# The low halves of the output projection made by GpSimd instead of VectorE

## What was changed

The eight low halves of `out 0` and `out 1` leave VectorE's list and stand in GpSimd's, behind `mix` and ahead of `hnorm`. They have a semaphore of their own, on which TensorE waits for those pieces. All other steps keep their order.

```diff
@@ DVE_STEPS
-    ("br", 0, 0), *low(("out", 0), 0, 1), ("br", 1, 2), ("br", 1, 1), ("gturn", 0), *low(("out", 0), 1, 2), ("br", 1, 0),
-    *low(("out", 1), 0, 1), ("gturn", 1), *low(("out", 1), 1, 2), *low(("out", 0), 2, 4), *low(("out", 1), 2, 4), ("out", 0), ("out", 1), ("hturn", 0),
+    ("br", 0, 0), ("br", 1, 2), ("br", 1, 1), ("gturn", 0), ("br", 1, 0), ("gturn", 1), ("out", 0), ("out", 1), ("hturn", 0),
@@ POOL_STEPS
-    ("unturn", 0, 1), ("mix",), ("hnorm",), ("sel", 0),
+    ("unturn", 0, 1), ("mix",), *low(("out", 0), 0, 2), *low(("out", 1), 0, 2), *low(("out", 0), 2, 4), *low(("out", 1), 2, 4), ("hnorm",), ("sel", 0),
@@
+POOL_LOW_NO = {s: n for n, s in enumerate([s for s in STEPS["pool"] if s[0] == "low"])}
@@ low_done
-        eng.wait_ge(low_ready, LOW_NO[step] + 1)
+        if step in POOL_LOW_NO:
+            eng.wait_ge(pool_low_ready, POOL_LOW_NO[step] + 1)
+        else:
+            eng.wait_ge(low_ready, LOW_NO[step] + 1)
@@ GpSimd's block
+            elif k == "low":
+                pool.wait_ge(*landed(UNITS[s[1]], s[2]))
+                halves = in_halves(s[1], s[2])
+                pool.tensor_tensor(halves[:, :, :, 0], as_f32(s[1], s[2]), halves[:, :, :, 1], ALU.subtract).then_inc(pool_low_ready, 1)
```

More of the change, by code:

```diff
@@ L444, in build_program @@
     stored = sem("y_stored")
-    split_hi, low_ready, x_split = sem("split_hi"), sem("low_ready"), sem("x_split")
+    split_hi, low_ready, pool_low_ready, x_split = sem("split_hi"), sem("low_ready"), sem("pool_low_ready"), sem("x_split")
     own_in, own_gained, own_hi, own_ready, memrows_in = (sem(n) for n in ("own_in", "own_gained", "own_hi", "own_ready", "memrows_in"))
```

## The computation

```python
def reference(x, mem, ...):                     # x: 1 x 1024 x 1024, float32
    z = _rms_norm(h, norm_mix) @ w_in
    ret = _retention(q_r, k_r, v_r)
    ret = ret * lax.rsqrt(jnp.mean(ret * ret, axis=-1, keepdims=True) + EPS)
    ...
    merged = (gate_r * (ret @ w_branch_ret) + gate_s * (ssm @ w_branch_s5) + gate_m * (mattn @ w_branch_mem))
    h = h + merged @ w_out                      # w_out: 1024 x 1024
    h = h + _peer(_rms_norm(h, norm_ffn), ...)  # 8 heads x 16 experts per token, gathered from memory
    return _rms_norm(h, norm_final)
```

## Where the time went without the edit

| | |
|---|---|
| median of three runs | 657.62 us |
| the profiled execution: time, span of the slowest core | 658.53 us, 656.5 us |
| spans of the eight cores | 651.5 to 656.5 us |
| PE busy | 515.8 us (79%) |
| DVE busy | 453.5 us (69%) |
| ACT busy | 163.8 us (25%) |
| POOL busy | 167.7 us (26%) |
| the low halves on DVE (line 1248, wf), 44 | 56.6 us, 1363 ns each |
| chain that ended last | PE 39%, DMA 23%, DVE 23%, issue 11% |
| weight pieces of 512 KB, from issue to landing | 9.4 us (median) |

### Profiler output for the unedited kernel

One profiled execution on the slowest core, in us unless ns is written; L12 is line 12 of the kernel. 1 busy time (PEld: TensorE's weight loads), 2 busy tenths in 40 slices (PEclk: granted clock), 3 DMA queues, 4 the chain that ended last, 5 costly groups with the idle time before them and its releaser, 6 DMA issues.

```text
span 656.5 us, 6483 instructions; the slowest of 8 cores (651.5 to 656.5 us)
## 1 busy us (share of the span) xinstructions
PE 515.8 (79%) x2028; PEld 261.0 (40%) x2046; DVE 453.5 (69%) x1183; ACT 163.8 (25%) x379; POOL 167.7 (26%) x179
## 2 busy tenths in 40 slices
PE   2999999999999898877859649639549759558874
PEld 0464586454455378633323223213214224223331
DVE  3968989786999956297594494494494494495444
ACT  3866743001142012321210221221121121021112
POOL 0125100000500013253624225224323424323300
PEclk9999999999999999997978789888787778887788
DMA  8995379328599939999999999999999999999993
GB/s 236 315 326 187 129 235 271 106 95 290 174 321 341 314 130 292 336 340 346 346 342 310 347 341 341 346 314 343 341 345 346 333 328 341 346 341 345 324 339 146
DMA packets 34738, 191.90 MB, mean 292 GB/s; under 512 B 3984, under 2 KB 4240, under 8 KB 17424
## 3 DMA queue, kind: packets, MB, share of 16 engines
q0 software_dynamic: 18432, 134.23, 59.8%
q1 hardware_dynamic: 15840, 56.66, 26.8%
q10 hardware_dynamic: 432, 0.61, 0.3%
HBM read 190.95 MB, written 0.52 MB: 292 GB/s over the span
## 4 chain that ended last, share of the span: by engine, by line
PE 39%; DMA 23%; DVE 23%; issue 11%; ACT 3%; POOL 1%; SPq 0%; POOLq 0%; DVEq 0%; ACTq 0%
DMA rows<-in_experts,idx 22%; PE main L954 10%; PE main L912 7%; PE main L914 7%; PE main L913 7%; PE main L1141 4%; DVE junk L1606 3%; DVE wf L1248 2%; DMA x_turned<-in_x_turned 2%; DVE match L1592 1%; DVE match L1593 1%; DVE chosen L1594 1%; PE misc L1149 1%; DVE ws L1438 1%; POOL rows L697 1%
## 5 line engine op out<-in xcount | busy, mean ns | idle before, releaser
L954 PE MATMUL main<-rows,diag 128*128 128x512 f32 x508 | 264.8, 684 | 108.5 <-ACT diag L724 108.5
L1606 DVE CUSTOM_DVE_ANT_0 junk<-rows,x_expert 128x1024 f32<-128x1024 f32 x128 | 154.1, 1225 | 123.7 <-DMA rows<-in_experts,idx 123.5
L954 PEld LDWEIGHTS main<-rows,diag 128*128 128x128 f32 x508 | 109.8, 221 | 263.5 <-issue 132.7
L697 POOL DMA_INDIRECT rows<-in_experts,idx x128 | 139.8, 1092 | 247.1 <-PE main L954 187.0
L912 PE MATMUL main<-w,x_turned 128*128 128x512 bf16 (+1 forms) x188 | 66.4, 353 | 13.9 <-DVE w L1244 9.5
L886 ACT ACTIVATE gel<-hid 128x4 f32<-128x4 f32 (+2 forms) x37 | 7.6, 205 | 246.7 <-DVE hid L1606 246.7
L914 PE MATMUL main<-w,x_turned 128*128 128x512 bf16 (+1 forms) x190 | 67.1, 353 | 0.2
L913 PE MATMUL main<-w,x_turned 128*128 128x512 bf16 (+1 forms) x188 | 66.4, 353 | 0.2
L1248 DVE TENSOR_TENSOR wf<-wf 128x1024 bf16<-128x1024 f32 x44 | 56.6, 1363 | 0.2
L724 ACT ACTIVATE diag<-con,fac 128x128 f32<-128x128 f32 x127 | 41.1, 390 | 8.3 <-DVE fac L1207 8.3
L641 POOL TENSOR_SCALAR stat<-stat 128x1 f32<-128x1 f32 (+2 forms) x11 | 5.4, 490 | 121.0 <-ACT x_rows L743 55.5
(11 more groups left out here) (346 smaller groups left out, 590.2 us busy)
## 6 DMA issues: line engine op xcount, KB each, us to landing
wf<-in_weights SPq DMA_DIRECT2D x44, 512.0 KB, 9.4
wf<-in_weights SPq DMA_DIRECT2D x4, 2048.0 KB, 12.1
stage<-in_weights SPq DMA_DIRECT2D x20, 256.0 KB, 9.5
x_turned<-in_x_turned SPq DMA_DIRECT2D x8, 512.0 KB, 8.1
x_rows<-in_x_rows SPq DMA_DIRECT2D x8, 512.0 KB, 9.9
more_stage<-in_weights SPq DMA_DIRECT2D x12, 256.0 KB, 10.3
apart<-in_weights SPq DMA_DIRECT2D x4, 512.0 KB, 7.1
rows<-in_experts,idx POOLq DMA_INDIRECT x128, 21.9
```

Source lines behind the costliest of these rows:

```text
L697: pool.indirect_dma_start(buf[n % NBUF][:, :], None, ins["experts"], bass.IndirectOffsetOnAxis(idx[:, n:n + 1], 0)).then_inc(got[n % NBUF] ...
L954: mm = pe.matmul(sum_ps[j][:, :], diag[:, n % 8, :], buf[n % NBUF][:, D + j * HALF:D + (j + 1) * HALF], start=False, stop=n == LAST - 1)
L1606: dve.tensor_tensor_reduce(junk[:, n % 2, :], buf[n % NBUF][:, 0:D], xe[:, :], 1.0, 0.0, ALU.mult, ALU.add, hid[:, n:n + 1]).then_inc(dott ...
```

## Measured

Slower: a run takes 1.5% more time than it did.

The kernel after takes 667.09 us (median of five runs, 666.52 to 668.01), against 657.39 us before in the same comparison: a ratio of 1.0148, 95% interval 1.0135 to 1.0160. It is 9.7 us slower. The forecast was 673 us, within 666 to 679 us.

What follows compares the result with a forecast made beforehand. The prediction took VectorE to bound the kernel where the change acts; an 18 us hold less 2.5 us saved gave +15.5 us, 673 us, range 666 to 679 us, with a chance of 0.88 for slower.

Steps and rivals of the forecast that it cites:

- VectorE bounds the stretch up to the GLU halves: From about 196 to 212 us VectorE runs without a gap; seven low halves of the branches alone hold the chain 8.59 us.
- a hold there is not given back later: VectorE reaches the GLU 18 us late, TensorE waits there, and the expert stage starts and ends later.
- 20 - 2 = 18 us: Hold before the GLU: eight GpSimd operations of 2.5 us, less about 2 us of PSUM reading beneath one of them.
- eleven two-input operations: VectorE's work from 196 us: retention scaling, three gate and seven branch low halves; each GpSimd operation finds one to hold up.
- The two engines alternate: From 196 us GpSimd and VectorE take turns, so each of GpSimd's eight operations holds up a VectorE two-input operation.
- The rival: GpSimd runs only in VectorE's gaps and PSUM reads, finishes before 226 us: 655 us; faster by over 0.2% given 0.09.
- 2 us of PSUM reading: Retention halves and the sum of y, reading PSUM, go on beneath one GpSimd operation: about 2 us off the hold.
- The saving of 2.5 us: Behind 214 us, two moved low halves were on the path, about 1 us and 1.27 us; with the wait behind, 2.5 us.
- 18 - 2.5: Sum of the hold before the GLU and the saving behind 214 us: +15.5 us, giving 673 us.

## Afterwards

### Why the prediction held, and which of its terms did not

Main cause of the measured 9.7 us: GpSimd's subtractions read SBUF while VectorE, which bounded the kernel there, ran operations with two SBUF inputs, and these were held. (One held operation, the GLU's high half, has a single input: 1.2 us of the loss.) From the scaling of the retention output to the GLU halves VectorE took 26.9 us in place of 16.4, 10.5 us more. Eight such subtractions added to the kernel before, with results that nobody reads, cost 11.0 us; sixteen fills of GpSimd in the same place, busy for 15.3 us but reading nothing, cost nothing that could be measured (ratio 1.0003, interval 0.9993 to 1.0014). A subtraction and a fill differ in more than their reading, in the length of one operation and in what they write (bf16 or float32), but both kept GpSimd busy and writing beside the same VectorE operations.

- That VectorE bounds the stretch up to the GLU halves, and that a hold there is not given back later: right. The prediction took the hold from two rows, one VectorE line that took 0.68 us alone and 1.76 us beside a GpSimd operation. That pair of records, not the engines' busy shares, gave the direction.
- The size of the hold, "20 - 2 = 18 us" (eight operations of 2.5 us, less 2 us beneath PSUM reads): wrong, 10.5 us measured. Two things were mis-sized. A GpSimd subtraction on 128x1024 takes 1.9 us, not the 2.5 us scaled from a float32 operation on 128x512 (1.29 us); here the second input and the output are bf16, and which difference makes it cheaper was not tried. That makes 15 us of eight. And a hold is shorter than the operation that causes it: seven of the eight held something, about 1.5 us each (1.2 to 1.8), since VectorE mostly arrives when part of it has passed. Two of the seven held the GLU halves and not, as counted beforehand, one of the eleven two-input operations ahead of them.
- "The two engines alternate": only partly. By the records GpSimd's fifth and sixth each ran after one VectorE low half, but its seventh waited through four of them in a row and ran when VectorE turned to PSUM. The rival, that GpSimd gets its turns only in VectorE's gaps and PSUM reads, did not hold either: GpSimd's first, second, fourth, fifth and sixth operations ran while one of the eleven VectorE operations stood held.
- That 2 us of PSUM reading would cover one GpSimd operation: right. The third ran from about 201.3 to 203.2, while VectorE copied from PSUM, and held nothing.
- The saving of 2.5 us from the low halves taken off VectorE behind 214 us: right in size, and it shows in full only when TensorE's clock stays up. With TensorE kept at work through the gap the way from the GLU halves to h took 19.4 us on the profiled core (19.4 to 20.0 on the eight), against 21.9 before.
- Not in the prediction: what the gap of 5.9 us in TensorE's work costs behind it. The granted clock fell to 0.50 and the matmuls behind the gap came at 0.43 us in place of 0.23, which cost 2.6 us on the profiled core, as much as was saved, and 1.9 us on the average of the eight.

So the sum was 18 - 2.5 where the trace has 10.5 - 2.5 + 2.6 = 10.6 us on the profiled cores (9.7 us in the times): an overestimate of the hold, made smaller by a cost left out. The means of the eight cores give 9.9 - 2.3 + 1.9 = 9.5 us. The forecast's range began at 666 us, and 667.09 us was measured. With TensorE kept at work, and so without the cost that was left out, the kernel took 664.9 us (1.0093 of the kernel before, which is 663.5 us on 657.4), below that range. So the direction and its cause were foreseen, but that the time fell inside the range is in part luck.

The holds' cause did not depend on where the results go, but it did depend on where they stand: with GpSimd's eight operations started only after the GLU halves the kernel took as long as before (ratio 0.9997, interval 0.9982 to 1.0012). There the holds fell on the gated sums and ate the 2.5 us.

Left open: what decides whether a waiting GpSimd operation or VectorE's next one goes first. On five cores the seven low halves of the branches took about 13.4 us and on three about 11.8, with the same program. Open too is why the run with TensorE kept at work was faster than its trace accounts for (6.1 us over the kernel before, against 7.7 to 8.2 in the trace).

### What to carry to other kernels

Work moved from VectorE to GpSimd was not free here where GpSimd read SBUF while VectorE had two inputs in SBUF to read: look for one pair of overlapping records in the trace before, count VectorE's two-input operations in the stretch where the moved work will stand, and price each GpSimd operation at its own length or a little less (here 1.5 us of hold for 1.9 us of work). Put it where VectorE reads PSUM or waits. A delay that opens a gap in TensorE's work can cost again behind the gap, so read the granted clock there before adding up a saving.

### What the runs showed of the hardware that was not expected

- A GpSimd subtraction of 128x1024, float32 minus bf16 into bf16, took 1.85 to 1.94 us unhindered; in float32 throughout, 128x512 took 1.29 us. Its record can be far longer: 7.80 us for the one that waited.
- A fill of 128x1024 on GpSimd took 0.95 us, and two-input operations of VectorE ran beside it at full speed (8.92 us for seven low halves, against 8.85).
- TensorE was idle from 214.9 to 220.8 us on core 3 after. Its granted clock was 1.00 in the rows up to 219 us, 0.74 in the row from 219 to 220 and 0.50 from 220 us on, and it was back at 1.00 in the row from 227 us, when TensorE had worked again since 220.8 us. On all eight cores after, with gaps of 4.8 to 5.9 us, it stood at 0.50 behind the gap; on all eight cores before it was 1.00 in every row from 200 to 228 us.
- The clock also fell where no cost is seen: with the eight subtractions added it was 0.65 between 208 and 212 us (core 3), and TensorE still stood idle afterwards (0.19 of 4.00 us busy from 216 us) until VectorE had the GLU halves.
